# C's loads move from ScalarE's queue to SyncE's, w_in comes in four chunks, and x goes ahead of the parameter transposes

### What does this kernel compute?

```python
hn = rmsnorm(h, ln_mix)
u = hn @ w_in                                   # 1024 x 1024
dt = exp(log_dt)
abar = exp(lr * dt) * (cos(li * dt) + i sin(li * dt))
gam = (abar - 1) / (lr + i li)
bb = gam * (b_re + i b_im)
x_t = abar * x_(t-1) + bb * u_t                  # 64 groups of 16 channels, 64 states each
y = Re(c * x) + d * u
...
h = h + v * sigmoid(g); h = h + hier_moe(rmsnorm(h)); out = rmsnorm(h)
```

### What does the change do?

The sixteen loads of C (128 runs of 256 bytes each) leave ScalarE and are issued by SyncE, behind x(0), x(1) and w_in. w_in is loaded in four chunks with a semaphore each, VectorE scales a chunk once it is there, and product 0 waits for each eighth of w_in by itself. The zeros of T are issued two by two behind the loads of x(2) to x(5). ScalarE squares x(0) ahead of the two sines, and TensorE transposes the parameters behind product 0.

```diff
@@ -173,7 +173,7 @@
         s_par = sem("params_loaded")
         s_bc = sem("b_and_d_loaded")
         s_c = sem("c_loaded")
-        s_win = sem("w_in_loaded")
+        s_win = [sem(f"w_in_loaded{j}") for j in range(4)]
         s_gm = sem("gain_loaded")
         s_wing = sem("w_in_scaled")
         s_ident = sem("ident_ready")
@@ -256,12 +256,16 @@
             sp.dma_start(pv[:, 1, :], lam_im.rearrange("(q a) n -> q (a n)", a=2)).then_inc(s_par, 16)
             sp.dma_start(pv[:, 2, 0:2], log_dt.rearrange("(q a) -> q a", a=2)).then_inc(s_par, 16)
             sp.dma_start(xt[0], xdma(0)).then_inc(s_x[0], 16)
-            sp.dma_start(w_in_sb, w_in.rearrange("(k p) n -> p k n", p=P)).then_inc(s_win, 16)
-            sp.dma_start(xt[1], xdma(1)).then_inc(s_x[1], 16)
-
-            sp.wait_ge(s_zero, 1)
-            for b in range(8):
-                sp.dma_start(T_v[b], zero).then_inc(s_tz, 16)
+            for j in range(4):
+                sp.dma_start(w_in_sb[:, 2 * j:2 * j + 2, :],
+                             w_in.rearrange("(k p) n -> p k n", p=P)[:, 2 * j:2 * j + 2, :]).then_inc(s_win[j], 16)
+                if j == 0:
+                    sp.dma_start(xt[1], xdma(1)).then_inc(s_x[1], 16)
+            for r, src in enumerate((c_re, c_im)):
+                v = src.rearrange("(t q a) c n -> t a q c n", t=4, a=2)
+                for t in range(4):
+                    for a in range(2):
+                        sp.dma_start(Cn[:, r, t, N * a:N * a + N], v[t, a]).then_inc(s_c, 16)
 
             def load_x(i):
                 sp.wait_ge(s_xn, i - 1)
@@ -269,6 +273,11 @@
 
             for i in range(2, TAU + 2):
                 load_x(i)
+                if i == 2:
+                    sp.wait_ge(s_zero, 1)
+                if i < 6:
+                    for b in (2 * i - 4, 2 * i - 3):
+                        sp.dma_start(T_v[b], zero).then_inc(s_tz, 16)
 
             for b in range(8):
                 sp.wait_ge(s_wc, 4 * b + 4)
@@ -415,19 +424,10 @@
 
         @block.scalar
         def _(act):
-            for r, src in enumerate((c_re, c_im)):
-                v = src.rearrange("(t q a) c n -> t a q c n", t=4, a=2)
-                for t in range(4):
-                    for a in range(2):
-                        act.dma_start(Cn[:, r, t, N * a:N * a + N], v[t, a]).then_inc(s_c, 16)
-
             act.wait_ge(s_par, 48)
             nc.scalar.activation(pv[:, 3, 0:2], pv[:, 2, 0:2], ACT.Exp).then_inc(s_act, 1)
             act.wait_ge(s_dve, 3)
             nc.scalar.activation(pv[:, 7, :], pv[:, 5, :], ACT.Exp).then_inc(s_act, 1)
-            act.wait_ge(s_dve, 13)
-            nc.scalar.activation(pv[:, 12, :], pv[:, 9, :], ACT.Sin).then_inc(s_act, 1)
-            nc.scalar.activation(pv[:, 13, :], pv[:, 10, :], ACT.Sin).then_inc(s_act, 1)
 
             def square(i):
                 act.wait_ge(s_x[i % 2], 16 * (i // 2 + 1))
@@ -482,6 +482,9 @@
                     store_u(i)
 
             square(0)
+            act.wait_ge(s_dve, 13)
+            nc.scalar.activation(pv[:, 12, :], pv[:, 9, :], ACT.Sin).then_inc(s_act, 1)
+            nc.scalar.activation(pv[:, 13, :], pv[:, 10, :], ACT.Sin).then_inc(s_act, 1)
             normalise(0)
             copy_hT(0)
             square(1)
@@ -623,9 +626,10 @@
             link(tt(out=pv[:, 19, :], in0=pv[:, 21, :], in1=pv[:, 14, :], op=ALU.mult))
             dve.sem_inc(s_pow, 1)
 
-            dve.wait_ge(s_win, 16)
             dve.wait_ge(s_gm, 16)
             for k in range(DC):
+                if k % 2 == 0:
+                    dve.wait_ge(s_win[k // 2], 16)
                 ts(w_in_sb[:, k, :], w_in_sb[:, k, :], M4[:, 0, 0, k:k + 1], None, ALU.mult).then_inc(s_wing, 1)
 
             dve.wait_ge(s_pt, 1)
@@ -891,11 +895,11 @@
 
             def product_u(i):
                 pe.wait_ge(s_hT, i + 1)
-                if i == 0:
-                    pe.wait_ge(s_wing, DC)
                 if i >= 2:
                     pe.wait_ge(s_ue, i - 1)
                 for k in range(DC):
+                    if i == 0:
+                        pe.wait_ge(s_wing, k + 1)
                     for nh in range(2):
                         last = nc.tensor.matmul(UP[i % 2][:, BK * nh:BK * nh + BK], hT[i % 2][:, P * k:P * k + P],
                                                 w_in_sb[:, k, BK * nh:BK * nh + BK], start=(k == 0), stop=(k == DC - 1))
@@ -934,13 +938,13 @@
                     last.then_inc(s_v, 1)
 
 
+            transpose_x(0)
+            transpose_x(1)
+            product_u(0)
             pe.wait_ge(s_pow, 1)
             for j, v in enumerate((16, 17, 18, 19)):
                 last = nc.tensor.transpose(AX2[0][:, PR * j:PR * j + PR], pv[:, v, :], ident[0:PR, 0:PR])
             last.then_inc(s_pt, 1)
-            transpose_x(0)
-            transpose_x(1)
-            product_u(0)
             pe.wait_ge(s_c, 16 * 16)
             for r in range(2):
                 dst = AX2[1] if r == 0 else UP[1]
```

### Where does the old version spend its time?

How to read it: one execution, slowest core, us unless ns; L and a number is a source line. 1 busy time by engine, 2 the same in 40 slices (tenths; PEclk the granted TensorE clock), 3 DMA queues, 4 the chain that set the end, 5 groups by cost and what they waited for, 6 DMA issues and landing times. The chain is left out here.

```text
span 2157.0 us, 30222 instructions
## 1 busy us (share of the span) xinstructions
PE 1762.9 (82%) x7610; PEld 1208.3 (56%) x7611; DVE 1116.4 (52%) x1660; ACT 716.8 (33%) x804; POOL 320.9 (15%) x405
## 2 busy tenths in 40 slices
PE   0998599479999789999438899889999999988810
PEld 0445444364555364545236787668888877766610
DVE  2682477534556301111465656765545566677728
ACT  1222331130111111111205545563434455566512
POOL 1010000000000000000221222212222222221115
PEclk9999899799999899999758999999999999999965
DMA  6105500352101241111216957986656577799787
GB/s 207 38 29 169 139 30 6 153 213 80 59 30 59 88 137 38 50 59 49 108 72 246 320 187 267 330 300 233 220 188 233 214 262 272 263 331 324 279 328 322
DMA packets 152325, 373.97 MB, mean 173 GB/s; under 512 B 20816, under 2 KB 29088, under 8 KB 151232
## 3 DMA queue, kind: packets, MB, share of 16 engines
q1 hardware_dynamic: 133776, 313.86, 41.7%
q0 software_dynamic: 13872, 49.97, 6.2%
q10 hardware_dynamic: 4624, 9.44, 1.1%
HBM read 308.99 MB, written 64.23 MB: 173 GB/s over the span
## 5 line engine op out<-in xcount | busy, mean ns | idle before, releaser
L1414 DVE TENSOR_TENSOR split<-raw,split 128x2048 f32 (+1 forms) x188 | 430.4, 2290 | 145.2 <-ACT split L1321 129.0
L1049 PE MATMUL UP<-arena 128*128 128x512 f32 x1024 | 447.3, 595 | 8.4 <-issue 7.3
L1321 ACT ACTIVATE split<-raw 128x2048 f32 (+1 forms) x188 | 359.8, 1915 | 192.2 <-DMA raw<-in_moe_w 97.4
L1522 PE MATMUL H<-split,xH 128*128 x736 | 302.2, 411 | 55.9 <-DVE split L1414 54.1
L1049 PEld LDWEIGHTS UP<-arena 128*128 128x128 f32 x1024 | 192.8, 191 | 239.9 <-issue 238.5
L1524 PE MATMUL H<-split,xL 128*128 x736 | 292.5, 397 | 0.0
L1523 PE MATMUL H<-split,xH 128*128 x736 | 291.8, 397 | 0.0
L900 PE MATMUL UP<-arena 128*128 128x512 f32 x512 | 223.4, 595 | 0.0
L1522 PEld LDWEIGHTS H<-split,xH 128*128 128x128 f32 x736 | 140.7, 191 | 92.8 <-issue 66.5
L750 DVE SCALAR_TENSOR_TENSOR arena<-arena,UP 128x512 f32<-128x512 f32 x32 | 22.0, 688 | 326.6 <-ACT arena L521 325.0
L900 PEld LDWEIGHTS UP<-arena 128*128 128x128 f32 x512 | 96.7, 191 | 116.0 <-issue 116.0
(11 more groups left out here) (234 smaller groups left out, 1918.6 us busy)
## 6 DMA issues: line engine op xcount, KB each, us to landing
raw<-in_moe_w SPq DMA_DIRECT2D x384, 512.0 KB, 4.5
arena<-in_x SPq DMA_DIRECT2D x32, 512.0 KB, 4.2
arena<-y_d SPq DMA_DIRECT2D x32, 512.0 KB, 19.1
arena<-W_d SPq DMA_DIRECT2D x16, 512.0 KB, 3.2
arena<-in_ssm_w_out SPq DMA_DIRECT2D x2, 4096.0 KB, 12.9
arena<-T_d SPq DMA_DIRECT2D x16, 512.0 KB, 3.6
arena<-G_d SPq DMA_DIRECT2D x32, 256.0 KB, 4.1
h_d<-arena SPq DMA_DIRECT2D x16, 512.0 KB, 2.9
```

The costliest lines, as they stand in the source:

```text
L1049: last = nc.tensor.matmul(UP[nh][:, BK * vg:BK * vg + BK], hT[i % 2][:, P * k:P * k + P], w[:, D * vg + BK * nh:D * vg + BK * nh + BK], st ...
L1321: nc.scalar.activation(out, raw[j % RAW][:, :], ACT.Copy).then_inc(s_pH, 1)
L1414: sub = lambda out, a, h: nc.vector.tensor_tensor(out=out, in0=a, in1=h.bitcast(F32), op=ALU.subtract)
L1522: nc.tensor.matmul(out, aH, wH[:, at], start=start, stop=False)
```

### How fast was the old version?

| | |
|---|---|
| time, median of 3 runs | 2166.44 us (2162.87 to 2169.13) |
| profiled execution | 2159.01 us, its span 2157.0 us |
| PE busy / DVE busy / ACT busy | 1762.9 / 1116.4 / 716.8 us |
| granted TensorE clock, mean | 0.931 of full speed |
| load of one x tile (512 KB), issue to landing, median of all 32 | 4.2 us |
| load of w_in (4096 KB) | one issue |

### Faster or slower?

New time over old: 0.9858, so faster.

The changed kernel takes 2137.38 us (median of 4 runs, 2129.46 to 2143.81) against 2165.48 before; the ratio over the runs is 0.9858, 95% interval 0.9833 to 0.9884 (the quotient of the two medians alone is 0.9870). That is 28.1 us between the medians; the interval allows 25 to 36 us. The span of the profiled execution is 2141.8 us (time 2143.81).

What follows compares the result with a forecast made beforehand. The prediction took the path as ScalarE's issues, tile 0, tile 1, products; 34 us gained at the first product less 2 at the second gave 32, so 2166.4 - 32 = 2134 us, 8 in 10 between 2126 and 2146.

Steps and rivals of the forecast that it cites:

- freeing it would start the first product near 20.5 us: Start, ScalarE: without C's issues tile 0's normalisation starts near 10.5 us, the first product near 20.5, 34 us earlier.
- The bad case that the prediction named: Start, SyncE: C's issues take 34 us after w_in lands near 25, second product near 70, time 2168 us.
- w_in being there in time: Before the first product: w_in's last chunk lands near 20 to 25 us, so the product hardly waits for it.
- the late zeros "cost nothing": First half: T's zero stores move into the gaps of the products and cost nothing.
- w_in lands earlier once C's small packets are behind it: Start, loads: w_in took 23.3 us beside C's packets; ahead of them in chunks, the last lands near 20 to 25.
- The sum: Whole kernel: 34 us gained at the first product less 2 at the second, 32 us; 2166.4 becomes 2134.
- what stands between tile 0 and the first product: Start: 12.1 us before from tile 0's normalisation to the first product, some 2.3 of them waiting for parameter transposes.
- x(2) costs the second product about 2 us: Second product: C issued by about 30 us, x(2) ready by 38, start near 40.5, about 2 us lost.
- the parameter transposes behind x: TensorE before the first product: the wait for parameter transposes, some 2.3 us, goes because they come later.

### Why was the prediction right, and which of its steps missed?

**The main cause: ScalarE was held by the issue of C's loads.** The prediction said that freeing it would start the first product near 20.5 us. Before, its first function came at 34.69 us; after, at 0.81, and the first product moved from 54.26 to 20.56. Moving C's loads to SyncE and nothing else brought the second product from 72.47 to 50.73 us, a lead of 21.7 of the 32.7 that the whole change gets, and the time to 2150.31 us against 2166.55. Giving them back to ScalarE in the changed kernel put the second product at 61.70, 21.9 us later than with the whole change, and the time to 2154.43. The cost was not the packets of C but the engine that stood at their issue: on SyncE they stall as well (19.42 us for the first eight), where only x(2) stands behind them, and x(2) was ready 0.8 us before its transposes. The bad case that the prediction named, C's issues as slow on SyncE as on ScalarE (34 us) and begun only when w_in is in, did not come: they ran from 5.73 to 30.43 us, 24.7 us, most of it while w_in landed.

The Trainium skill, "DMA: Bandwidth & Descriptors", section "Issuing engines are not separate DMA queues", says that issuing on several engines saves only the issue time on the sequencer, "which is usually small relative to the DMA itself". The runs agree that the queues share their engines (loads that GpSimd issues put off w_in, issued by SyncE, by 7.4 us, below), but the trace does not agree on the size here: eight C loads of 32 KB each held ScalarE for 28.09 us.

**The rest: w_in in chunks with x(1) behind the first, and the zeros out of x(2)'s way.** The prediction counted on w_in being there in time. With w_in in one load again and x(1) behind it the second product started at 51.30 us instead of 39.78 (2147.16 us in all): VectorE waited for w_in until 25.50 and x(1) was squared at 26.86. TensorE then waited for x(1), until 30.84, and not for w_in, whose first eighths were scaled by then; the chunks and the place of x(1) were not run apart. With T's zeros ahead of x(2) again it started at 50.51 (2145.52 us): x(2) was issued at 39.00 instead of 30.47. Each of the two alone takes back about 11 us, and so did having neither (with C's loads moved and nothing else the second product started at 50.73). The prediction said that the late zeros "cost nothing"; that holds (from the second product's start to the end of the eighth it is 101.4 us before and after), but it missed that they are half of a pair on which a third of the gain rests.

**A step that missed: w_in lands earlier once C's small packets are behind it.** It was put at 20 to 25 us. It was in at about 26.2, as before (26.1). C was not what slowed it: with C's loads issued by ScalarE beside it, a chunk of w_in landed after 19.1 us (median) instead of 18.3. The loads of b and d, which GpSimd issues from 3.7 us on (b in runs of 64 bytes, d in single elements of 4), did: held back until w_in had landed, they let DMA move 368 instead of 228 GB/s from 6 to 16 us, and w_in was in at 18.85. Whether it is the short runs, their number or GpSimd's way of issuing is not shown. The sum survived because product 0 takes its first chunks while the last is on its way: it took 15.60 us instead of 15.10. The Trainium skill, "DMA: Bandwidth & Descriptors", sections "Specifications" and "Why small descriptors are slow (HBM only)", gives 512 bytes as the least transfer for the full rate and names a fixed cost per packet. The trace agrees with the direction, with the rates just given.

**A step that missed, and was made good by luck: what stands between tile 0 and the first product.** The prediction had tile 0 normalised near 10.5 us and 9.8 us from there to the first product. Tile 0 came at 9.87 and the rest took 10.7 us. The 2.3 us for the parameter transposes were saved, as forecast, but x(1) was taken to be there in time: it landed near 15.5 us, some 12 us after its issue, beside w_in, and its square waited 1.34 us for it. The two errors, 0.6 and 0.9 us, nearly cancel, so that 20.56 lies beside the 20.5 forecast.

**A step that missed: x(2) costs the second product about 2 us.** x(2) was issued at 30.47 and ready at 38.07, very near the 30 and 38 that were forecast, but what its transposes waited for, until 38.84, was VectorE's copy of C (the wait named DVEq), not x(2). The second product came 19.22 us behind the first and not 18.21, so 1.0 us was lost: 0.5 in the longer first product (15.60 against 15.10), the rest, by the order of the instructions, in the parameter transposes, which now stand between the products.

**A term that was worth less than said: the parameter transposes behind x.** It was booked with 2.3 us. With the old order of the sines and the transposes the first product did start 2.4 us later (22.96), but the second only 0.8 us later (40.58), and the time was 2135.12 us, which can't be told from that of the change.

**The sum.** 32 us were forecast. 32.7 arrived at the second product, 30.5 after the first half's states (the products with W took from 205.70 to 229.10, 23.4 us, and before from 237.87 to 259.62, 21.8 us; 0.7 of the 1.6 us are longer waits for W's loads within them, 4.6 against 3.9), 29.1 at the start of the experts, and the medians lie 28.1 us apart. The predicted 2134 us is 3.4 below the measured 2137.38. The lead was forecast well at the second product, and the profiled runs lose 3.6 us of it before the experts, in stages that were taken to pass it on whole. But the medians can't confirm a loss of that size, since their interval, 25 to 36 us, holds the whole lead too, and that the later stages always take some is not shown: with C's loads moved alone the lead was 21.7 us at the second product and 24.3 at the start of the experts (1112.0 against 1136.3).

### What carries over to other kernels?

Look at the first microseconds by engine, DMA issues among them: an engine that must compute early should not issue many small loads while large transfers are on their way. Here SyncE took them at no visible cost; no other engine was tried. When the first limit is gone, the next can be two steps at the same height (here a whole weight load with an input tile behind it, and stores ahead of the next input tile); undoing each by itself shows each as worth the full amount, and only the pair brings it. Judge a change at the start of a long kernel at a mark near it, and take the end to end time only as the check.

### What did the runs show that had not been expected?

- Many small loads at the start can take more than a third of the rate: 228 against 368 GB/s from 6 to 16 us, with 0.5 MB of b and d in short runs the only difference in what the kernel asks for by then. But 7.4 us of earlier w_in gave only 2.2 us at the second product.
- The clock moves the lead by a microsecond or two on the way. From first start to last start the products for T took from 189.6 to 205.2 us before (15.6 us) and from 167.9 to 181.8 with C moved alone (13.9 us). The granted clock (third number from the end) is 0.88 in the one window and full speed in the other; the first 32 of these products took 3.49 us before and 1.92 with C moved alone. With the whole change they took 3.48, so this makes no difference between before and after. The windows, of before and of C moved alone:

```profile
189.60:203.50 13.90, 13.88 (x224) 13.39 (x226) 7.66 (x12) 0.00 (x0) 0.00 (x0) 0.88 1.04 313
```

```profile
167.80:181.00 13.20, 13.13 (x242) 13.16 (x244) 8.37 (x14) 0.00 (x0) 0.00 (x0) 1.00 1.03 313
```

- A gap on TensorE costs more than itself. With the zeros ahead of x(2), TensorE stood 10.74 us, and the clock after it was at the lower of its two levels (0.50, 1.2 GHz):

```profile
48.70:54.00 5.30, 5.22 (x13) 3.19 (x14) 4.63 (x20) 3.19 (x5) 0.74 (x2) 0.50 0.35 102
```

  The product that begins in it took 15.88 us instead of 13.90.
- The expert stage, the same instructions in each kernel, lasted from 912 to 929 us in the profiled runs of these kernels, a scatter larger than most parts of this change.
